# Second projection of a streaming-encoder layer summed in two PSUM banks, with token factors spread by row copies

**Profiler page.** One profiled execution on the slowest core, in us unless ns is written; L12 is line 12 of the kernel. 1 busy time (PEld: TensorE's weight loads), 2 busy tenths in 40 slices (PEclk: granted clock), 3 DMA queues, 4 the chain that ended last, 5 costly groups with the idle time before them and its releaser, 6 DMA issues.

```text
span 243.4 us, 5623 instructions; the slowest of 8 cores (240.8 to 243.4 us)
## 1 busy us (share of the span) xinstructions
PE 228.6 (94%) x2476; PEld 133.1 (55%) x2476; DVE 110.8 (46%) x181; ACT 93.4 (38%) x198; POOL 17.7 (7%) x27
## 2 busy tenths in 40 slices
PE   0399999999999999999999999999999999899993
PEld 0325778776756555655555566565555555453330
DVE  6304969897699401102024866223443434674001
ACT  2212793868995400502027741103241404644000
POOL 0101151002020300000000000000101010001000
PEclk9999999999999999999999999999999999999998
DMA  6999999999999999999999999999999999999911
GB/s 154 239 370 326 345 324 289 380 337 341 333 339 341 341 338 337 315 318 310 310 339 342 347 334 349 343 339 347 342 350 337 338 333 329 312 350 337 347 58 43
DMA packets 11282, 76.66 MB, mean 315 GB/s; under 512 B 1294, under 2 KB 1528, under 8 KB 2426
## 3 DMA queue, kind: packets, MB, share of 16 engines
q1 hardware_dynamic: 10816, 75.37, 92.2%
q10 hardware_dynamic: 442, 0.94, 1.6%
HBM read 76.04 MB, written 0.27 MB: 314 GB/s over the span
## 4 chain that ended last, share of the span: by engine, by line
PE 90%; DMA 4%; DVE 3%; ACT 1%; issue 0%; SPq 0%; ACTq 0%
PE bank L536 38%; PE bank L492 9%; PE bank L494 8%; PE bank L493 8%; PE bank L763 8%; PE bank L567 4%; DMA stage<-w_q_dram 4%; PE bank L505 4%; PE bank L613 3%; PE bank L547 3%; DVE stage_lo L1019 1%; PE bank L702 1%; ACT w_hi L786 1%; PE bank L574 1%; PE bank L664 1%; PE bank L638 1%
## 5 line engine op out<-in xcount | busy, mean ns | idle before, releaser
L536 PE MATMUL bank<-stage,h_f 128*32 128x256 f32 (+1 forms) x1536 | 85.6, 380 | 0.0
L536 PEld LDWEIGHTS bank<-stage,h_f 128*32 128x32 f32 (+1 forms) x1536 | 45.4, 101 | 35.7 <-issue 1.8
L1019 DVE TENSOR_TENSOR stage_lo<-stage,w_hi 128x2048 fp32r<-128x2048 f32 x18 | 41.0, 2288 | 15.0 <-ACT w_hi L786 14.9
L786 ACT ACTIVATE w_hi<-stage 128x2048 fp32r<-128x2048 f32 x18 | 34.0, 1910 | 6.2 <-DMA stage<-w_mq_dram 4.5
L1081 DVE TENSOR_TENSOR tok<-bank,root_rows 128x512 f32<-128x512 f32 x16 | 10.3, 686 | 40.5 <-PE bank L536 40.5
L937 ACT ACTIVATE up_t<-bank,params 128x64 f32<-128x64 f32 x44 | 13.7, 414 | 39.2 <-PE bank L567 37.7
L492 PE MATMUL bank<-w_hi,h_hi 128*66 128x512 f32 (+1 forms) x56 | 22.7, 405 | 0.9 <-DVE stage_lo L1019 0.9
L494 PE MATMUL bank<-w_hi,h_lo 128*66 128x512 f32 (+1 forms) x56 | 22.0, 393 | 0.0
L493 PE MATMUL bank<-stage_lo,h_hi 128*66 128x512 f32 (+1 forms) x56 | 22.0, 393 | 0.0
L763 PE MATMUL bank<-stage,act 128*64 128x512 f32 x88 | 19.3, 593 | 0.0
L973 POOL TENSOR_TENSOR stat<-stat,neg_half 128x2 f32<-128x2 f32 (+3 forms) x7 | 9.2, 1316 | 129.6 <-DVE stat L1048 129.6
(11 more groups left out here) (130 smaller groups left out, 232.9 us busy)
## 6 DMA issues: line engine op xcount, KB each, us to landing
stage<-w_up_dram SPq DMA_DIRECT2D x22, 1024.0 KB, 9.7
stage<-w_gate_dram SPq DMA_DIRECT2D x12, 1024.0 KB, 14.3
stage<-w_down_dram SPq DMA_DIRECT2D x11, 1024.0 KB, 13.1
stage<-w_conv_dram SPq DMA_DIRECT2D x6, 1024.0 KB, 28.6
stage<-w_branch_dram SPq DMA_DIRECT2D x6, 1024.0 KB, 8.1
stage<-w_o_dram SPq DMA_DIRECT2D x4, 1024.0 KB, 8.7
stage<-w_q_dram SPq DMA_DIRECT2D x4, 512.0 KB, 12.0
stage<-w_mk_dram SPq DMA_DIRECT2D x2, 1024.0 KB, 20.3
```

The source lines that it names most:

```text
L536: last = nc.tensor.matmul(ps[chunk][quadrant * QUAD:quadrant * QUAD + tokens.stop - tokens.start, half], xs[chunk][:, kk, tokens], w[:, at ...
L786: nc.scalar.activation(w_hi[:, s % SPLIT_SLOTS, 0:WIDTH[PIECES[n]]], staged(n), ACT.Copy).then_inc(hi_ready, 1)
L1019: nc.vector.tensor_tensor(stage_lo[:, n % STAGE_SLOTS, part], staged(n), w_hi[:, s % SPLIT_SLOTS, part].bitcast(f32), ALU.subtract).then_i ...
```

**Timings so far.**

- median time: 244.84 us (2 runs, 244.73 to 244.95)
- profiled execution: time: 245.17 us
- its span on the slowest core (core 7): 243.4 us; the cores from 240.8 us
- TensorE (PE) busy: 228.6 us, 94%
- VectorE (DVE), ScalarE (ACT), GpSimd (POOL) busy: 110.8, 93.4, 17.7 us
- granted TensorE clock, mean: 0.997 (core 7)
- moved by DMA: 76.66 MB, 315 GB/s over the span

**Computes.**

```python
h = rms_norm(x, norm_mix)
b_c, c_c, x_c, q, k, v, mq, g = split(h @ w_in)         # g: 3 gates of 1024
y_conv = (b_c * causal_dwconv(c_c * x_c, conv_w)) @ w_br_conv
y_attn = sliding_window_attention(rms_norm(q), rms_norm(k), v, rel_bias, sinks) @ w_br_attn
y_mem = memory_attention(rms_norm(mq), mk, mv) @ w_br_mem
g_conv, g_attn, g_mem = split(sigmoid(g + b_gate))
x = x + (g_conv * y_conv + g_attn * y_attn + g_mem * y_mem) @ w_o
h = rms_norm(x, norm_ffn)
gt, val = split(causal_dwconv(h @ w_up, ffn_conv_w, ffn_conv_b))    # "up"
x = x + (silu(gt) * val) @ w_down                                   # "down"
```

**Modification.**

- `root_rows` is no longer made by TensorE: nine copies of runs of rows (`ROOT_RUNS`) write it, on GpSimd for x and on VectorE for up.
- The transposes of conv 2 and the memory attention's matmuls move to other places among the gates' pieces.
- The splits of the last up chunk's two pieces are issued at other places in ScalarE's and VectorE's order.
- Down uses two banks of 256 columns, with 4 matmuls of 256 columns for each row block where there were 2 of 512; the first bank is signalled ahead of the second, and each engine copies one bank on 128 partitions. The weights of down are laid out on the host to match. The last row block comes in two transfers of 256 KB.
- The distance table is read as 64 rows and 2 rows, in two transfers.

The planning code (`STEPS`, `BANKED`) follows the same order and isn't shown. In full, but for that:

```diff
+ROOT_RUNS = [(0, 0, 0, T), (1, 0, QUAD, QUAD), (1, QUAD, 2 * QUAD, QUAD), (1, 2 * QUAD, 3 * QUAD, T - 2 * QUAD),
+             (2, 0, 2 * QUAD, 2 * QUAD), (2, 2 * QUAD, 0, T - 2 * QUAD),
+             (3, 0, 3 * QUAD, QUAD), (3, QUAD, 0, QUAD), (3, 2 * QUAD, QUAD, T - 2 * QUAD)]
...
+        last_loaded = [sem(f"last_loaded{half}") for half in range(2)]
+        def out_half(half):
+            return bass.AP(tensor=out.tensor, offset=half * HALF_COLS, ap=[[COLS, 2], [D, OWN], [1, HALF_COLS]])
         block = ctx.enter_context(nc.Block())
...
+            for j in range(LAST_DOWN):
                 load(("down", "piece", j), w_down[j])
-            rows_of, columns = Y_HALVES[0]
+            load(("down", "piece", LAST_DOWN), w_down[LAST_DOWN][:, 0:D], slice(0, D))
+            for half in range(2):
+                at_half = slice(D + half * COLS, D + (half + 1) * COLS)
+                sp.dma_start(staged(PIECES.index(("down", "piece", LAST_DOWN)))[:, at_half], w_down[LAST_DOWN][:, at_half])\
+                    .then_inc(last_loaded[half], 16)
             sp.wait_ge(y_ready[0], 1)
-            sp.dma_start(out[:, columns], y[rows_of, :]).then_inc(stored, 16)
+            sp.dma_start(out_half(0), y[:, 0:HALF_COLS]).then_inc(stored, 16)
...
-            def turn_roots(n, roots):
-                ps = bank_for(("roots", n))
-                for c in range(QB):
-                    last = nc.tensor.matmul(ps[:, c:c + 1], turned_ident[0:T, P - c * QUAD:2 * P - c * QUAD], roots, start=True, stop=True)
-                signal(("roots", n), last)
...
-            project_pair("gates", 0, (own_f, own_f), (0,))
+            project_pair("gates", 0, (own_f, own_f), (0, 1))
             turn(("conv", 2))
-            project_pair("gates", 0, (own_f, own_f), (1,))
...
+            def attend_memory():
...
                 project_pair("gates", n, (own_f, own_f), (0,))
+                if n == 1:
+                    attend_memory()
                 turn_pair("gates", n - 1)
                 project_pair("gates", n, (own_f, own_f), (1, 2, 3))
...
-            project_pair("ups", 0, (m_f, m_f), (2,))
-            pe.wait_ge(scale_ready, 1)
-            turn_roots(1, stats("up_scale", T))
-            project_pair("ups", 0, (m_f, m_f), (3,))
+            project_pair("ups", 0, (m_f, m_f), (2, 3))
...
-            ps = bank_for(("down",))
-            for rows_of, columns in Y_HALVES:
-                nc.tensor.matmul(ps[rows_of, :], ident[0:T, HALO:T], x2[:, columns], start=True, stop=False)
+            ps = [bank_for(("down", half)) for half in range(2)]
+            for half in range(2):
+                for rows_of, columns in Y_HALVES:
+                    at_half = slice(columns.start + half * HALF_COLS, columns.start + (half + 1) * HALF_COLS)
+                    nc.tensor.matmul(ps[half][rows_of, 0:HALF_COLS], ident[0:T, HALO:T], x2[:, at_half], start=True, stop=False)
             for j in range(FB // 2):
                 pe.wait_ge(act_ready, j + 1)
                 w = whole_piece(("down", "piece", j))
                 for k in range(2):
-                    for rows_of, columns in Y_HALVES:
-                        last = nc.tensor.matmul(ps[rows_of, :], act[:, 2 * j + k, :],
-                                                w[:, k * D + columns.start:k * D + columns.stop],
-                                                start=False, stop=(2 * j + k == FB - 1))
+                    for half in range(2):
+                        if 2 * j + k == FB - 1:
+                            pe.wait_ge(last_loaded[half], 16)
+                        for n, (rows_of, _) in enumerate(Y_HALVES):
+                            from_w = (2 * k + half) * COLS + n * HALF_COLS
+                            last = nc.tensor.matmul(ps[half][rows_of, 0:HALF_COLS], act[:, 2 * j + k, :],
+                                                    w[:, from_w:from_w + HALF_COLS],
+                                                    start=False, stop=(2 * j + k == FB - 1))
+                        if 2 * j + k == FB - 1 and half == 0:
+                            signal(("down", 0), last)
                 signal(("down", "piece", j), last)
...
-            act_.dma_start(rel_window, bass.AP(tensor=rel_dram.tensor, offset=0, ap=[[1, T], [1, FLIP]]))\
-                .then_inc(relflip_in, 16)
+            for a, b in ((0, OWN), (OWN, T)):
+                act_.dma_start(rel_window[a:b, :], bass.AP(tensor=rel_dram.tensor, offset=a, ap=[[1, b - a], [1, FLIP]]))\
+                    .then_inc(relflip_in, 16)
...
             for i in range(0, LAST_UP - 2, 2):
+                if i == LAST_UP - 4:
+                    split_to("up", LAST_UP, "piece", 0)
                 last_tap(i)
                 last_tap(i + 1)
+                if i == LAST_UP - 4:
+                    split_to("up", LAST_UP, "piece", 1)
                 silu(i)
                 silu(i + 1)
-            split_to("up", LAST_UP, "piece", 1)
...
+            act_.wait_ge(pe_done, DONE[("down", 1)])
+            nc.scalar.activation(y[:, HALF_COLS:COLS], bank[BANK[("down", 1)]][:, 0:HALF_COLS], ACT.Copy).then_inc(y_ready[1], 1)
             act_.wait_ge(y_ready[1], 1)
-            act_.dma_start(out[:, columns], y[rows_of, :]).then_inc(stored, 16)
+            act_.dma_start(out_half(1), y[:, HALF_COLS:COLS]).then_inc(stored, 16)
...
+            nc.gpsimd.memset(root_rows[:, :], 0.0).then_inc(rows_cleared, 1)
             root("x")
+            pool.wait_ge(rows_cleared, 1)
+            pool.wait_ge(root_ready, ROOT["x"])
+            for n, (side, at, to, count) in enumerate(ROOT_RUNS):
+                nc.gpsimd.tensor_copy(root_rows[to:to + count, side:side + 1], one_stat("x", 0)[at:at + count, :]).then_inc(x_spread, 1)
+                pool.wait_ge(x_spread, n + 1)
...
-            take_root_rows(1)
+            dve.wait_ge(scale_ready, 1)
+            wait_taken(dve, ("raw", ("gate", GATE_CHUNKS - 1)))
+            for side, at, to, count in ROOT_RUNS:
+                ins = nc.vector.tensor_copy(root_rows[to:to + count, side:side + 1], stats("up_scale")[at:at + count, :])
+            then(ins)
...
-                if i == LAST_UP - 2:
-                    split_to("up", LAST_UP, "piece", 1)
                 take_tiles(("up", i))
                 take_tiles(("up", i + 1))
+                if i >= LAST_UP - 4:
+                    split_to("up", LAST_UP, "piece", (i - LAST_UP + 4) // 2)
...
+            dve.wait_ge(pe_done, DONE[("down", 0)])
+            nc.vector.tensor_copy(y[:, 0:HALF_COLS], bank[BANK[("down", 0)]][:, 0:HALF_COLS]).then_inc(y_ready[0], 1)
```

More of the change, by code:

```diff
@@ L52 @@
 UP_CHUNKS = FB // 2
+LAST_DOWN = FB // 2 - 1
 QUAD = 32
@@ L149, in _plan @@
     result("mq")
-    result("roots", 0)
     raw("conv", 0, parts=(1,))
@@ L162, in _plan @@
     result("attn")
-    raw_pair("gates", 0, (0,))
+    raw_pair("gates", 0, (0, 1))
     result("conv", 2)
-    raw_pair("gates", 0, (1,))
     result("mprobT", 0)
@@ L168, in _plan @@
     raw_pair("gates", 0, (2, 3))
-    result("mattn")
     for n in (1, 2):
         raw_pair("gates", n, (0,))
+        if n == 1:
+            result("mattn")
         turns("gates", n - 1)
@@ L187, in _plan @@
     result("gain", 8)
-    raw_pair("ups", 0, (1, 2))
-    result("roots", 1)
-    raw_pair("ups", 0, (3,))
+    raw_pair("ups", 0, (1, 2, 3))
     for n in range(1, LAST_UP // 2):
@@ L197, in _plan @@
     raw("up", LAST_UP, parts=(1,))
-    BANKED.append(("down",))
+    BANKED.extend([("down", 0), ("down", 1)])
     for j in range(FB // 2):
-        piece("down", "piece", j, finishes=[("down",)] if j == FB // 2 - 1 else ())
+        if j == LAST_DOWN:
+            signal(("down", 0))
+        piece("down", "piece", j, finishes=[("down", 1)] if j == LAST_DOWN else ())
         if j == 0:
@@ L393, in trunk @@
         y_ready, stored = [sem(f"y_ready{half}") for half in range(2)], sem("stored")
+        rows_cleared, x_spread = sem("rows_cleared"), sem("x_spread")
         dve_chain = sem("dve_chain")
+        last_loaded = [sem(f"last_loaded{half}") for half in range(2)]
+        def out_half(half):
+            return bass.AP(tensor=out.tensor, offset=half * HALF_COLS, ap=[[COLS, 2], [D, OWN], [1, HALF_COLS]])
         block = ctx.enter_context(nc.Block())
@@ L422, in _, with load @@
         def _(sp):
-            def load(piece, src):
+            def load(piece, src, columns=slice(None)):
                 n = PIECES.index(piece)
@@ L427, in load @@
                     sp.wait_ge(pe_done, DONE[PIECES[n - STAGE_SLOTS]])
-                sp.dma_start(staged(n), src).then_inc(w_loaded[n % STAGE_SLOTS], 16)
+                sp.dma_start(staged(n)[:, columns], src).then_inc(w_loaded[n % STAGE_SLOTS], 16)
             def load_all(key, src, parts=2):
@@ L456, in _ @@
             load_all(("up", LAST_UP), w_up[2 * LAST_UP:2 * UP_CHUNKS])
-            for j in range(FB // 2):
+            for j in range(LAST_DOWN):
```

(35 more changed lines are left out.)

**Effect.** The edit cost 1.1% of the run time.

The kernel became slower: 247.28 us (median of 11 runs, 246.29 to 249.48) after 244.83 us (10 runs, 244.14 to 245.92); ratio 1.0108, 95% interval 1.0079 to 1.0137. The forecast was 241.4 us, range 240.2 to 243.2. The profiled execution took 246.29 us, its slowest core (core 3) spans 244.5 us.

A forecast was written before the change was run, and what follows sets the result against it. TensorE was taken to bound the kernel, with the weights' transfers ahead of it. Savings of 1.8 + 0.4 + 0.9 + 0.3 = 3.4 us were to turn 244.84 into about 241.4 us, range 240.2 to 243.2 us.

The forecast's parts named there:

- The tail: 0.3 us shorter: Last copy out of PSUM, 0.68 us for 64x512, becomes 128x256 and half as long; one bank leaves earlier: 0.3 us.
- The rival that was named for the slower side: Down's 256-column matmuls don't hide doubled weight loads: 0.07 us more per pair of 64-column groups, 6 us, about 247.5 us.
- TensorE's two groups of matmuls for the token factors gone: Both sets of root matmuls, 0.84 and 0.98 us, leave TensorE's chain: together 1.8 us saved.
- fewer interruptions of the projections: Pair projections on TensorE: about three interruptions of 0.14 us each fall away, 0.4 us saved.
- no wait for the low parts of the last up chunk's weights: Earlier splits of the last up chunk remove TensorE's wait of 0.93 us for the low parts: 0.9 us saved.
- Down's matmuls unchanged within 0.5 us: Down on TensorE: twice as many matmuls at half the width, the same work, so its time unchanged within 0.5 us.
- The loads stay ahead by about 2 us: With TensorE 3 us earlier and the loads not, the last weights still land about 2 us before use.
- the cut of the last load gains nothing: Last load in two halves gains nothing: from 231 to 234 us DMA share is 0.35 while TensorE is full.

**Why the prediction was wrong.**

It forecast 241.4 us, 3.4 us less than before, and the kernel took 247.28 us, 2.45 us more. **The main cause is the description of the two output stores.** Each was rewritten as 2 x 64 rows of 1 KB, so that its outermost dimension is 2; the stores of 256 KB then run on two of the 16 DMA engines, as the DMA share of 0.13 says, and the core's last wait is 7.4 us instead of 2.2 us. Three comparisons show it. The kernel before with nothing but its stores described as 2 x 32 rows of 2 KB waited 8.2 us, and its ratio to before was 1.0161 (1.0071 to 1.0251). The changed kernel with each store as two transfers of 64 rows waited 1.9 us; on one chip it took 270.6 us and the changed kernel 274.43 us, and on the four cores at the higher clock, whose slowest is compared, 260.2 and 265.8 us. The change's part on down alone, which brings these stores, was 2.2% slower than before (1.0163 to 1.0279), and all of the change but that part was not slower (ratio 1.0016, 0.9978 to 1.0054).

Point by point:

- **The tail: 0.3 us shorter.** This is the step that failed. It looked at the copies out of PSUM, and they did become shorter: on VectorE 0.42 us for 128x256 after 0.68 us for 64x512, on ScalarE 0.38 after 0.59 us. It took the stores as unchanged because bytes and queues were, and never read the new access pattern `[[COLS, 2], [D, OWN], [1, HALF_COLS]]`, which stands in the diff. The tail after TensorE's end grew from 3.9 to 8.5 us. The rival that was named for the slower side, down's doubled weight loads at 6 us, was the wrong one; that its 247.5 us lies near the measured 247.28 us is luck.
- **TensorE's two groups of matmuls for the token factors gone, fewer interruptions of the projections, and no wait for the low parts of the last up chunk's weights: 3.1 us less.** This held in the trace of the changed kernel. TensorE ended 3.1 us earlier by the medians of the eight cores, and 3.6 us earlier on the slowest core (235.96 against 239.51 us). What each of the three parts gave wasn't measured apart. The wait for the low parts (0.93 us before) is not safely gone: on the third chip of the experiments it was there again on four of eight cores with the down part undone (0.3 to 1.5 us), and on three with the four stores (0.3 to 0.6 us).
- **Down's matmuls unchanged within 0.5 us.** This held: 17.44 us for 160 of them, where 80 of twice the width took 17.34 us. The weight loads, doubled to 12.5 us busy, are hidden.
- **The loads stay ahead by about 2 us, and the cut of the last load gains nothing.** This margin, a condition of the whole saving, was too large. It was read from one core of one execution, in a window where the DMA share had fallen to 0.35; until 228 us it was 1.00 at 348 GB/s. In the profiled execution of the changed kernel three of eight cores waited 0.5 to 1.0 us for down's weights. On the third chip of the experiments, at full clock, the change without its down part brought TensorE to down early and then made it wait 2.1 to 4.1 us for them on all eight cores: ratio 1.0016 (0.9978 to 1.0054), the saving gone within the interval. The changed kernel with each store as two transfers of 64 rows was at 0.9978 (0.994 to 1.0016) there, and waited 1.8 to 3.9 us for down's weights. On a chip where the mean granted clock was 0.915 in the kernel before, it didn't wait for them in the profiled execution, but was granted only 0.899: ratio 1.0026 (0.9974 to 1.0077). So even without the store the forecast of 1.4% was not reached on any chip where it was measured. On its page "HBM Reference", section "Specifications (TRN2)", the Trainium skill gives about 358 GB/s for each core when both cores of a pair stream; the 321 to 343 GB/s of the kernel with the down part undone, with all 16 engines busy, are 90 to 96% of that, which agrees with loads that are near what a core gets. What the cut of the last load is worth wasn't settled: it made no difference at a clock of 0.90 (263.47 against 263.51 us), where no core of the profiled executions waited for down's weights.

**What to carry to other kernels.**

When a store or load is rewritten, read its access pattern as closely as its bytes: keep a long dimension outermost (64 rows here), and split the transfer where the layout would put a 2 there. A DMA share of 0.13 in a tail is two engines of sixteen. And where TensorE and the DMA engines both are busy for nearly the whole span, as here, time taken off TensorE is worth only the loads' lead, which has to be read on every core.

**What the runs showed of the hardware that was not expected.**

- The DMA share follows the outermost dimension of a store: 0.13 with 2 and 0.24 with 4, with waits of 8.2 and 5.1 us for 256 KB; with 64 rows outermost it was 2.2 us, and 1.9 us as four transfers.
- The same kernel before took 244.8, 247.35, 263.5 and 272.69 us in four sets of runs, the last three on three chips. In the slowest two, the mean granted clock of TensorE was about 0.92, and 0.87 on cores 4 to 7 in the slowest, and 192 matmuls that take 10.50 us at full clock took up to 12.74 us in the kernels profiled there.
- In these two sets the changed kernel with its stores as four transfers was granted a lower mean clock than the kernel before: 0.899 against 0.915 over all cores of one chip, and 0.902 against 0.916 on cores 0 to 3 of the other. At full clock there was no such difference (1.00 for both). What in the change brings this wasn't tested.
- The ratio of that kernel to the one before was 1.003, 0.992 and 0.998 in three of these sets; the 0.992 comes from four cores at the lower clock, and the slowest of the other four took 260.2 us in both kernels. A gain of 1% on TensorE can't be told from one set.
